# Second half of the output weights loaded during the mLSTM stage of each pass

**Profiler page.** The page is one execution under the profiler, slowest core; times in us unless marked ns, Lnnn a source line. Parts: engine busy times, 40 slices in busy tenths (PEclk is TensorE's granted clock), DMA queues, the critical chain, the costliest instruction groups (busy, mean ns, idle before and its releaser), DMA issues.

```text
span 1249.3 us, 22316 instructions; the slowest of 8 cores (1232.9 to 1249.3 us)
## 1 busy us (share of the span) xinstructions
PE 939.6 (75%) x5295; PEld 506.5 (41%) x5354; DVE 689.2 (55%) x1610; ACT 537.6 (43%) x1134; POOL 375.0 (30%) x456
## 2 busy tenths in 40 slices
PE   3989888786677868589986778767673877767867
PEld 2446344333334433244444445444341444434323
DVE  4333555553357663363356776666424578788415
ACT  3553555553454431245554555555324433333113
POOL 5101222223215443001123334333212355454400
PEclk9898999998799978799988788998776989898879
DMA  9272222222143225722613442344215354222363
GB/s 206 57 130 35 35 35 35 35 34 35 26 76 52 35 51 171 183 113 80 102 32 90 95 97 54 73 100 101 56 37 108 97 145 120 89 86 89 118 141 152
DMA packets 78807, 106.36 MB, mean 85 GB/s; under 512 B 4731, under 2 KB 63739, under 8 KB 78558
## 3 DMA queue, kind: packets, MB, share of 16 engines
q0 software_dynamic: 16960, 39.85, 20.4%
q1 hardware_dynamic: 61726, 65.08, 16.7%
HBM read 117.78 MB, written 26.98 MB: 116 GB/s over the span
## 4 chain that ended last, share of the span: by engine, by line
PE 41%; DVE 20%; issue 16%; ACT 8%; DMA 7%; POOL 3%; DVEq 2%; another core or an unknown queue 1%; POOLq 1%; ACTq 1%; SPq 0%
PE bank L653 19%; DMA s_woB<-w_out 5%; PE bank L638 5%; PE bank L699 5%; DVE s_AC L1571 3%; PE bank L748 2%; PE bank L685 2%; DVE s_t1t L1454 1%; DVE s_SG L1624 1%; DVE s_t1t L1459 1%; POOL s_SQ L1875 1%; DVE s_Vp L1659 1%; DMA s_xtH<-x 1%; DVE s_Cst L1493 1%
## 5 line engine op out<-in xcount | busy, mean ns | idle before, releaser
L653 PE MATMUL bank<-s_xnT,s_wr 128*128 128x384 bf16 (+1 forms) x1889 | 430.6, 380 | 99.4 <-ACT s_QS L1020 26.2
L653 PEld LDWEIGHTS bank<-s_xnT,s_wr 128*128 128x128 bf16 x1920 | 189.8, 105 | 273.9 <-issue 160.0
L1097 ACT ACTIVATE s_Stt<-s_SG,s_Rt 128x128 f32<-128x128 f32 x120 | 48.2, 401 | 205.2 <-DVE s_SG L1624 198.8
L1875 POOL TENSOR_TENSOR s_SQ<-s_Oh 128x384 bf16<-128x384 f32 (+1 forms) x40 | 38.4, 959 | 200.8 <-ACT s_Oh L1109 200.3
L1828 POOL DMA_DIRECT2D s_wr<-w_seq x60 | 36.0, 600 | 177.1 <-PE bank L653 107.0
L1624 DVE SCALAR_TENSOR_TENSOR s_SG<-s_SG,s_Rt,bank 128x128 f32<-128x128 f32 x128 | 43.7, 342 | 75.6 <-PE bank L752 41.3
L1240 ACT ACTIVATE s_junk<-s_Y 128x512 bf16<-128x512 f32 x34 | 21.4, 630 | 120.3 <-DVE s_Y L1775 119.7
L748 PE MATMUL bank<-s_Stt,s_QMf 128*128 128x128 f32 x240 | 59.4, 332 | 10.9 <-ACT s_Stt L1097 10.4
L1571 DVE TENSOR_TENSOR_SCAN s_AC<-s_msk,s_A 128x384 f32<-128x384 bf16 (+1 forms) x40 | 42.3, 1058 | 43.3 <-ACT s_A L1038 43.2
L1866 POOL TENSOR_TENSOR s_QMf<-s_QS,s_A 128x512 f32<-128x512 bf16 (+2 forms) x40 | 45.5, 1145 | 67.1 <-ACT s_Rt L1051 53.6
L1886 POOL TENSOR_TENSOR s_On<-s_Oh,s_ssh 128x384 bf16<-128x384 f32 (+1 forms) x40 | 37.8, 957 | 80.9 <-ACT s_ssh L1122 60.0
(11 more groups left out here) (261 smaller groups left out, 2010.9 us busy)
## 6 DMA issues: line engine op xcount, KB each, us to landing
s_wr<-w_seq POOLq DMA_DIRECT2D x60, 512.0 KB, 6.1
s_Y<-x SPq DMA_DIRECT2D x17, 512.0 KB, 6.6
y<-s_Y SPq DMA_DIRECT2D x17, 512.0 KB, 2.6
s_Sst<-sS SPq DMA_DIRECT2D x16, 512.0 KB, 5.7
sSo<-s_Sst SPq DMA_DIRECT2D x16, 512.0 KB, 4.2
s_Cst<-sC SPq DMA_DIRECT2D x16, 512.0 KB, 4.1
sCo<-s_Cst SPq DMA_DIRECT2D x16, 512.0 KB, 3.1
s_xtO<-x SPq DMA_DIRECT2D x9, 512.0 KB, 8.9
```

Of the source, the lines that this page charges most:

```text
L653: m = e.matmul(banks[b][:, 0:n], lhsT=wr[:, slot, k, :], rhs=xnT[:, k, c0:c0 + n], start=k == 0, stop=k == 7)
L1097: e.activation(func=AF.Copy, out=Stt[i % 2][:], in_=SG[:, h, :], scale=Rt[h % 2][:, i:i + 1]).then_inc(*a_tile.up(p, h, i, "St"))
L1875: e.tensor_tensor(out=SQ[:, 0:t1 - t0, :], in0=Oh[:, o:o + t1 - t0, :], in1=Oh[:, o:o + t1 - t0, :], op=ALU.mult).then_inc(*g_post.up(p, h ...
```

**Starting point.**

| | before |
|---|---|
| time, median of 3 runs | 1248.81 us (1245.56 to 1280.11) |
| the profiled execution's own time | 1250.95 us |
| its span on the slowest core | 1249.3 us |
| spans of the 8 cores | 1232.9 to 1249.3 us |
| TensorE matmul busy | 939.6 us (75%) |
| VectorE busy | 689.2 us (55%) |
| ScalarE busy | 537.6 us (43%) |
| GpSimd busy | 375.0 us (30%) |
| granted TensorE clock, mean of the slowest core | 0.883 |
| `woB` on the chain that ended last | 5% of the span |

**Reference program.**

```python
xn = rmsnorm(x, g_norm)
proj = xn @ w_in                                  # 1024 -> 7 x 1024
xm, zm, om, fh, qh, ih, zh = split(proj)
xc, conv_new = causal_conv(xm, conv_buf, conv_w, conv_b); xc = silu(xc)
q, k = per_head(xc) @ w_q, per_head(xc) @ w_k
v = per_head(xm) @ w_v
gates = concat(q, k, v) @ w_gate + b_gate
hm, C1, n1, m1 = mlstm_scan(q, k, v, ig, lf, C0, n0, m0)
hm = (layernorm(hm) * sigmoid(om) + m_skip * xc) * silu(zm)
oh, S1 = hgrn2_scan(silu(qh), (1 - lb) * sigmoid(-fh), ih, logf, S0)
oh = rmsnorm(oh) * silu(zh)
y = x + concat(hm, oh) @ w_out
y_out = rmsnorm(y, g_final)
```

**Change tried.**

`woB` becomes two places, one for each pass. In pass 0 it lies where the sample states (`Cst`, `Cdb`) lie in pass 1, and is issued right behind `woA`. In pass 1 it lies in the first eight blocks of the ring `wr`, and is issued at step 32 of the mLSTM stage, after the last projection that reads the ring. The gate tiles (`mskg` to `T1`) move to the place of `woA`, and so the load of `woA` waits until the decay factors are computed (`a_gate` "DEC"). In the output stage the tiles lie in another order: five of the rows of x are loaded into `Y` ahead of the stage's start instead of three, and in pass 0 the first rows for the next pass (`xtO`) are loaded after it. VectorE waits for the stores of `y` at the start of the HGRN2 stage of pass 1.

```diff
         with ExitStack() as s2:
+            with ExitStack() as sg:
+                mskg, IG, SPt, GN, AG, MT, T1 = (sb(n, [4, 1152], F32, sg) for n in ("mskg", "IG", "SPt", "GN", "AG", "MT", "T1"))
+                bigm = sb("bigm", [4, 128], F32, sg)
             woA = sb("woA", [128, 16, 512], BF16, s2)
+            with ExitStack() as sg:
+                Cst = [sb("Cst%d" % i, [128, 4, 257], F32, sg) for i in range(3)]
+                Cdb = [sb("Cdb%d" % i, [128, 4, 258], BF16, sg) for i in range(2)]
+            woB0 = sb("woB0", [128, 8288], BF16, s2)[:, 0:8192].rearrange("p (k n) -> p k n", k=16)
...
             with ExitStack() as s4:
-                xtO = [sb("xtO%d" % i, [128, 1024], F32, s4) for i in range(2)]
                 Y = sb("Y", [128, 9, 1024], F32, s4)
-                woB = sb("woB", [128, 16, 512], BF16, s4)
-                xtO.append(sb("xtO2", [128, 1024], F32, s4))
+                xtO = [sb("xtO%d" % i, [128, 1024], F32, s4) for i in range(3)]
...
+        woB = [woB0, wr[:].rearrange("p b k n -> p (b k n)")[:, 0:8192].rearrange("p (k n) -> p k n", k=16)]
...
-                wo = woB if hf else woA
+                wo = woB[p] if hf else woA
...
+                if p == 1:
+                    e.wait_ge(*d_y[1].at(0, 7))
                 for u in range(nu):
                     kmod(p, 0, u)
...
+            def load_out(p, hf):
+
+                for q in range(2):
+                    e.dma_start(out=(woB[p] if hf else woA)[:, 8 * q:8 * q + 8, :],
+                                in_=w_out_d[q * 1024:(q + 1) * 1024, hf * 512:(hf + 1) * 512].rearrange("(k p) n -> p k n", p=128)
+                                ).then_inc(*(d_woB if hf else d_woA).up(p))
...
-                for q in range(2):
-                    e.dma_start(out=woA[:, 8 * q:8 * q + 8, :], in_=w_out_d[q * 1024:(q + 1) * 1024, 0:512].rearrange("(k p) n -> p k n", p=128)
-                                ).then_inc(*d_woA.up(p))
+                e.wait_ge(*a_gate.at(p, "DEC"))
+                load_out(p, 0)
+                if p == 0:
+                    load_out(0, 1)
                 if p == 1:
-                    e.wait_ge(*a_gate.at(1, "DEC"))
                     s_decay(0)
...
+                    if p == 1 and A == 32:
+                        e.wait_ge(*p_zo.at(1, 11, 1, "o"))
+                        load_out(1, 1)
...
-                for q in range(2):
-                    e.dma_start(out=woB[:, 8 * q:8 * q + 8, :], in_=w_out_d[q * 1024:(q + 1) * 1024, 512:1024].rearrange("(k p) n -> p k n", p=128)
-                                ).then_inc(*d_woB.up(p))
...
-                for i in range(3):
+                for i in range(5):
                     e.dma_start(out=Y[:, i, :], in_=x_d[x_row(p, i)]).then_inc(*d_yx[i].up(p))
-                if p == 0:
-                    for i in range(2):
-                        e.dma_start(out=xtO[i][:], in_=x_d[x_row(1, i)]).then_inc(*d_x[i].up(1, i))
                 stage_end(e, END["mlstm%d" % p])
-                for i in range(3, tiles(p)):
+                for i in range(5, tiles(p)):
+                    if p == 0:
+                        e.dma_start(out=xtO[i - 5][:], in_=x_d[x_row(1, i - 5)]).then_inc(*d_x[i - 5].up(1, i - 5))
                     e.dma_start(out=Y[:, i, :], in_=x_d[x_row(p, i)]).then_inc(*d_yx[i].up(p))
-                    if i == 5 and p == 0:
-                        e.dma_start(out=xtO[2][:], in_=x_d[x_row(1, 2)]).then_inc(*d_x[2].up(1, 2))
```

More of the change, by code:

```diff
@@ L189, in build_program @@
                 with ExitStack() as sg:
[L190 to L197, removed]
                     T3 = sb("T3", [4, 1152], F32, sg)
@@ L211, in build_program @@
                 xst = sb("xst", [128, 2, 512], F32, sm)
-                Cst = [sb("Cst%d" % i, [128, 4, 257], F32, sm) for i in range(3)]
-                Cdb = [sb("Cdb%d" % i, [128, 4, 258], BF16, sm) for i in range(2)]
             with ExitStack() as s4:
-                xtO = [sb("xtO%d" % i, [128, 1024], F32, s4) for i in range(2)]
                 Y = sb("Y", [128, 9, 1024], F32, s4)
-                woB = sb("woB", [128, 16, 512], BF16, s4)
-                xtO.append(sb("xtO2", [128, 1024], F32, s4))
+                xtO = [sb("xtO%d" % i, [128, 1024], F32, s4) for i in range(3)]
                 gfin = sb("gfin", [128, 1024], F32, s4)
```

**Outcome.** Change in run time: -1.5%.

The changed kernel takes 1228.32 us (median of 8 runs, 1224.98 to 1230.98) against 1248.39 us (median of 10 runs) for the kernel before on the same chip. The ratio is 0.9851 with a 95% interval of 0.9835 to 0.9867: 1.5% faster, 16.6 to 20.6 us. The medians also hold runs in which one die was disturbed; the ratios leave those out.

A forecast was written before the change was run, and what follows sets the result against it. Both output stages were taken to wait for the second half of the output weights, leaving TensorE idle. Minus 26.2, minus 5 for restarts, plus 9 to 10 of costs gave about minus 22 us: 1227 us, range 1217 to 1243.

The forecast's parts named there:

- Both waits of TensorE on the load: Output stages of both passes: TensorE's idle time before its first matmul on the second half goes, minus 26.2 us.
- The slow restart after each wait: Matmuls behind each wait in the output stages run at full pace, another 5.6 us, counted nearly whole.
- Pass 0 would give its whole part of these: Output stage of pass 0: 14.6 us of wait and 2.7 us of slow restart would be gained whole.
- The sample states' load would meet the delayed load of the first half: Second pass: the first half's load, waiting for the decay factors, meets the first state load, which takes 5 us more.
- Two loads ahead of the ring's next blocks in pass 0: First pass: two loads, some 28 us, stand ahead of the ring's next weight blocks, a cost of 2 us.
- later rows and slow early tiles: Later output rows and slower early tiles in the output stages, a cost of 2 to 3 us.
- 9 to 10 us of costs: Sum of the costs charged for the sample states, ring blocks, later rows and slower early tiles: plus 9 to 10 us.
- The rival, early loads as slow as in the output stages: Ring blocks 25 us late, second pass's sample states another 26: about 1270 us; slower by over 2% had chance 0.03.

The follow-up runs named there:

- its four variants: Changed kernel with: GpSimd's pass-1 drain left out, 1222.38 us; one load behind the meeting, 1226.54; only pass 0 early, 1237.01; only pass 1 early, 1242.5.

**Why the prediction was right, and where its steps were not.**

The time came out as forecast, 1228.32 us against 1227, but two errors of opposite sign stand in the sum, and that they nearly cancel is luck. The gain has one main cause: TensorE no longer idles for the second half of the output weights. Most of it is pass 0's: the output stage there takes 60.8 us instead of 74.3, 13.5 us less, and 74.4 us again when only pass 1 loads early. In pass 1 the mLSTM and output stages together gain 5.1 us; with the load put back behind the meeting in that pass they keep 2.3 us of this, so the early load itself gives 2.8 us. The reason for so little is GpSimd's drain at the meeting after the mLSTM stage: it waits for the load that was just moved ahead of it. With the drain left out the kernel took 1222.38 us, ratio 0.9788 to the kernel before, where the changed kernel has 0.9851.

**Both waits of TensorE on the load, 26.2 us, would go.** They went, but in pass 1 another took their place. GpSimd issues the load some 15 us before it reaches the meeting, the load takes 26.6 us, and the drain, 12.7 us on the slowest core, ends with it. The stage with its meeting grew by 8.9 us (the meeting itself comes 10.6 us later, while GpSimd's last product comes 0.5 us later); the output stage behind it shrank by 14.0 us, since part of the first half's work and the whole load lay before its start. Net 5.1 us, where the forecast had 9.4 for this pass (11.5 of wait and 2.9 of restart, less 5 for the sample states). This is the step that failed: an early load was priced by when its data is needed, and not by who must wait for it on the way.

**The slow restart after each wait, 5.6 us, would mostly go.** In pass 0 it went: the first 8 matmuls on the second half take 1.89 us. In pass 1 it only moved: after the stand for want of banks, 8 matmuls take 3.57 us. The granted clock of those stretches (from and to in us, then the clock third from the end), before and after:

```profile
1205.00:1215.00 10.00, 7.61 (x22) 2.83 (x23) 0.69 (x1) 0.21 (x1) 0.00 (x0) 0.59 0.10 16
```

```profile
1175.00:1180.00 5.00, 3.79 (x9) 1.35 (x10) 3.77 (x6) 3.25 (x9) 0.00 (x0) 0.50 0.74 264
```

Before the change, the 10 us that hold the end of pass 1's wait and the restart showed a granted clock of 0.59 of full speed; in the changed kernel the 5 us that hold the stand's end and the restart show 0.50, the lower of the two levels, 1.2 GHz.

**Pass 0 would give its whole part of these, 14.6 us of wait and 2.7 us of restart.** It gave 13.5 us. The matmuls on the second half start 16.2 us earlier, counted from the stage's start, but the stage also norms the next pass's input, one tile to each output tile, in rounds of 4.7 us at first and 5.6 us later through ScalarE, GpSimd and VectorE. While TensorE stood idle before, this chain got ahead: the three rounds after the wait began without one. Now TensorE waits for it at every round but one (on the slowest cores 8.9 us in 8 waits, where it was 7.4 us in 5; means of the 8 cores 9.2 and 7.2 us). So 2.0 of the 2.7 us that were lost stand in these waits; that the remainder is due to them too isn't shown. That the norm is a chain of its own was left out of the sum.

**The sample states' load would meet the delayed load of the first half: 5 us.** It costs 0.7 us. GpSimd takes up the first of them 30.8 us after the stage's start, mean of the cores, where it was 30.2; on the chain of the slowest core 6.29 us stand where 5.06 stood. The state loads come on another queue, and were hardly held back by the two issues of the first half beside them.

**Two loads ahead of the ring's next blocks in pass 0: 2 us, and later rows and slow early tiles: 2 to 3 us.** Not seen: the mLSTM stage of pass 0 takes 158.0 us, 158.3 before. The four issues there did take long, 29.4 us from the first issue to the last landing on the slowest core, but TensorE waited for no ring block in that stage on any core. The rows of x were no cost but a gain: with five of them ahead, VectorE's wait for them in the output stage of pass 1 fell from 1.3 to 13.2 us over the cores to 0.5 to 1.7. So 9 to 10 us of costs were charged and about 1 arose, while the drain, 7.9 us of the kernel's time by the run without it, was not foreseen; that is why the total fits.

The rival, early loads as slow as in the output stages, was partly true: the two issues of the second half took 21.2 and 26.7 us in pass 0 from issue to landing, where in the output stages before they took 26.1 and 33.4 us in pass 0 and 21.7 and 25.8 us in pass 1. But TensorE needed neither these nor the ring's blocks behind them before they came.

The HGRN2 stage of pass 1 took 372.6 to 374.5 us in the changed kernel and its four variants, and 376.0 in the kernel before (means of the cores, which lie up to 8 us apart in one kernel); nothing in it explains that, and it stays open. It is at most 3.4 us.

**What to carry to other kernels.**

When a load is moved ahead of a barrier, look for what the barrier drains: here GpSimd was held at its drain until its own load had landed (up to 15.3 us), and with it all that meet there. Either let the load land before (with half of it issued behind the meeting, the drain took 2.4 us), or announce the engine by a semaphore on an instruction behind its last product, with no drain (7.9 us here). And a wait that is removed is worth its length only if no second chain has used the time: here the norm of the next pass had, and at least 2.0 us of 16.2 were gone. And a change of several parts is worth splitting: 2.3 of the 5.1 us that the last two stages gained here did not come from the early load.

**What the runs showed of the hardware.**

GpSimd's drain covers the loads that GpSimd has issued, though their rows in the trace end after 1 us: it ended 0.4 us after the last landing on all 8 cores, and took 2.3 to 2.4 us at the same meeting in the kernels that had no load in flight there. In the kernel before it did so too, without harm: a load issued at 1180 us was followed by a drain of 26.5 us at the last meeting, long over when TensorE was done. SyncE's drain, with five row loads in flight (issued from 1153.23 us, landed from 1162.6 to 1172.0), took 0.12 us.

The DMA engines, by stretches (at the end of each line granted clock, DMA share and GB/s), in pass 0 with the two halves of the weights under way, in pass 1 with first little but the weights and then the rows of x beside them (after the time come the busy times of TensorE's matmuls and weight loads, VectorE, ScalarE and GpSimd):

```profile
356.00:366.00 10.00, 8.06 (x50) 4.29 (x51) 4.35 (x13) 5.33 (x12) 0.56 (x1) 1.00 1.17 167
```

```profile
1150.00:1155.00 5.00, 5.00 (x29) 2.49 (x28) 2.96 (x9) 0.00 (x0) 3.17 (x5) 1.00 1.01 149
...
1165.00:1170.00 5.00, 5.00 (x25) 2.27 (x24) 0.00 (x0) 0.00 (x0) 0.00 (x0) 1.00 1.09 321
1170.00:1175.00 5.00, 0.48 (x3) 0.00 (x0) 0.00 (x0) 0.00 (x0) 0.00 (x0) 0.86 0.76 146
```

The DMA share is full in three of these stretches, yet the column shows 149 to 167 GB/s with the float32 to bfloat16 loads nearly alone, and 321 where rows of x go along. That need not mean that these loads are slow, for the column counts bytes as they are written, and they read twice as many. The page shows it:

```profile
q0 software_dynamic: 16960, 39.85, 21.1%
q1 hardware_dynamic: 61726, 65.08, 17.0%
...
HBM read 117.78 MB, written 26.98 MB: 118 GB/s over the span
```

GpSimd's queue q0 holds casting loads alone, and 2 x 39.85 + 65.08 - 26.98 MB is 117.8 MB, what was read. By that, 149 to 167 GB/s written are an estimated 298 to 334 GB/s read. What limits such a load wasn't tried.

The Trainium skill, "DMA: Bandwidth & Descriptors", section "SWDGE vs HWDGE vs iDMA", says that a cast during a load is done only by loads issued from GpSimd. By that rule this load can't simply go to SyncE, whose drain took 0.12 us; no run here tried it.
